# Heads 4 to 7 of an expert layer's queries computed inside its first four expert steps, with eight free tile slots and two accumulators

## The chip, the cores and the metric

The kernel runs on one core of a Trainium2 chip. The metric is the device time of one execution in microseconds. A core has TensorE (PE), VectorE (DVE), ScalarE (ACT) and GpSimd (POOL), which each run their own list of instructions in order and meet at semaphores, SyncE (SP), which here only issues transfers, and 16 DMA engines that all transfers share.

## What is computed

A decoder trunk of two layers over 256 tokens of width 1024. Each layer has a token mixer, a cross attention and an expert layer, the last of which the change touches:

```python
def peer_ffn(x, w_pq, sub_keys, peer_u, peer_v):
    q = jnp.einsum('bsd,dhk->bshk', x, w_pq).reshape(B, S, PEER_HEADS, 2, PEER_HALF)      # 8 heads, 2 x 128
    sc = jnp.einsum('bshpk,hpnk->bshpn', q, sub_keys).astype(jnp.float32)                 # 128 keys each
    s_top, i_top = lax.top_k(sc, PEER_TOPK)                                               # 16 of 128, twice
    cand = (s_top[..., 0, :, None] + s_top[..., 1, None, :])                              # 256 pairs
    f_s, f_pos = lax.top_k(cand, PEER_TOPK)                                               # 16 experts of 16384
    gates = jax.nn.softmax(f_s, axis=-1)
    # for each token and each of its 8 x 16 experts e:
    #   out += gelu(x . peer_u[e]) * gate[e] * peer_v[e]
```

For every token 128 expert rows are fetched, of 1024 values `peer_u` and 1024 of `peer_v`, float32. That is 268 MB per layer.

## The kernel before

**Dense parts.** Weights come as a stream of 29 panels per layer, 128 x 4096 floats (2 MB) each, into two panel slots; SP issues panel k when the panel before the last is used up (lines 350 to 355). A panel is cut into eight pieces of 128 x 512. For each piece ACT writes a rounded copy, `w_hi` (L1261, `highs`), DVE the rest, `w_lo` (L717, `rests`), and PE multiplies both with the split activations, 12 matmuls per piece. There are four piece slots, so ACT may be three pieces ahead of PE. Panels 25 to 28 hold the query weights, two heads each.

**Queries and scores.** `column_panel` (L448, L452, L453) computes two heads per panel. After the first piece of the next panel PE computes the two heads' scores for both row blocks of 128 tokens (L660, `expert_scores`, units `sc0` to `sc7`); ACT copies queries and scores out (L1249). Queries of all heads (`peer_qT`) stand in the arena, the SBUF area that all stages share.

**Choosing experts.** For one head and one row block DVE runs `top_halves` (L813, L816), `top_halves_rest`, `top_halves_second`, `top_pairs`, `top_pairs_second`, `top_lookup` and `top_experts` (L865 to L869). For step 0 these stand between the `rests` of panels 26 and 27. ACT and DVE make the gates (`gate_exps` L1299, `head_gates`).

**Expert steps.** A layer has 16 steps, row block 0 with heads 0 to 7, then row block 1 with the same. A step has 16 tiles, one per chosen expert; a tile is a gather of one row of 2048 floats for each of 128 tokens, issued by POOL (L1550), into one of eight slots. For every tile DVE computes a dot product (L1196), after every second tile ACT makes the two weights (L1505, L1509) and writes each as a diagonal matrix (L1515), and PE multiplies it with the second half of the tile into the accumulator `pair` (L690, two matmuls in the code, four records per tile). That gives the slot back (`tile_used`). After dot products 2 to 8 of a step DVE runs a piece of the choice for the step behind it.

Slots 5 and 6 lie where the split activations are, slot 7 where the keys are, so POOL waits for the last query matmul ahead of tile 5 of a pair of steps (`wait_proj_done(e, l, "pq7")`) and for the last scores ahead of tile 7 (`"sc7"`).

Between the row blocks DVE copies the next block of x into `x_now` (L1222), waits until PE has used all tiles, and adds `pair` to x (L1225); PE waits for that (`acc_free`) before it clears `pair` (L681).

When 252 tiles of a layer are used, SP issues the next layer's parameters and first two panels.

## Time and profile before

| | |
|---|---|
| Median of 3 runs | 2073.5 us (2070.31 to 2073.97) |
| Profiled execution | 2076.43 us, its span 2074.6 us |
| Bytes moved in the span | 670.81 MB, mean 323 GB/s |
| Share of the gathers' queue | 62.5% of 16 engines' span |
| Busy in the span | PE 83%, DVE 68%, ACT 44%, POOL 31% |
| Chain that ended last | PE 42%, DMA 33%, DVE 13%, issue 5%, ACT 4% |
| Mean granted TensorE clock | 0.989 |

The page's line of DMA shares in 40 slices reads nine tenths from slice 9 to 20 and from 29 to 39: the two expert stretches. The dense parts fill the other slices. Times in the rows are microseconds from the start of the span. A row of windows gives a stretch and its length, the busy time of PE, of PE's weight loads, of DVE, ACT and POOL with the number of their instructions, the granted TensorE clock, the DMA share and GB/s. The order of reading is: windows for what is full, groups for what waits, then the timelines of single engines at the start, the middle and the end of an expert stretch.

### The profile page before, as it was taken

The page shows a single profiled execution, that of the slowest core. Times are in us where ns is not written, and L with a number is a line of the kernel's source. Part 1 is how long each engine was busy: PE and PEld are TensorE (multiplying, and loading weights), DVE is VectorE, ACT ScalarE, POOL GpSimd, SP SyncE. Part 2 cuts the span into 40 slices and gives each one's busy share as a digit, 9 for nine tenths or more (in the row PEclk, how much of TensorE's full clock was granted, in tenths as well). Part 3 has the DMA queues.
Part 4 walks back from the last instruction along what each step waited for, and adds up shares of the span by engine and source line. Part 5 has one row for each costly group of instructions (what it writes and reads, how often), then busy time and mean ns, then how long its engine had stood idle before and what let it go on. Part 6 is the DMA issues. An engine that isn't in the chain of part 4 may idle for free.

```text
span 2074.6 us, 23473 instructions
## 1 busy us (share of the span) xinstructions
PE 1712.9 (83%) x6332; PEld 1031.9 (50%) x6336; DVE 1408.0 (68%) x3153; ACT 906.1 (44%) x2237; POOL 642.2 (31%) x529
## 2 busy tenths in 40 slices
PE   8999999977777687777799999998777777777775
PEld 6787988732222232222277879886322222322222
DVE  5578655766776676677666786467677677767766
ACT  5565555433334334333365655554333433433332
POOL 0000000255544455455300000003454544545452
PEclk9999999999999999999999999999999999999999
DMA  7444443699999999999954435347999999999996
GB/s 278 163 183 163 163 183 122 243 418 422 422 422 422 422 396 422 422 422 422 422 216 159 169 146 202 139 163 306 421 422 422 422 422 399 423 422 422 422 422 284
DMA packets 85102, 670.81 MB, mean 323 GB/s; under 512 B 9904, under 2 KB 10032, under 8 KB 11312
## 3 DMA queue, kind: packets, MB, share of 16 engines
q0 software_dynamic: 73728, 536.90, 62.5%
q1 hardware_dynamic: 11168, 132.12, 16.9%
q8 instruction: 36, 0.59, 0.1%
q10 hardware_dynamic: 144, 0.98, 0.1%
q14 instruction: 26, 0.21, 0.0%
HBM read 668.92 MB, written 1.05 MB: 323 GB/s over the span
## 4 chain that ended last, share of the span: by engine, by line
PE 42%; DMA 33%; DVE 13%; issue 5%; ACT 4%; DVEq 1%; ACTq 1%; POOL 0%; POOLq 0%; SPq 0%
DMA arena<-experts,expert 32%; PE pair L690 9%; DVE arena L1196 7%; PE mm L422 7%; PE mm L425 7%; PE mm L426 7%; PE mm L448 3%; PE mm L452 3%; PE mm L453 3%; ACT arena L1515 1%; DVE top_ix L830 1%; ACT weight L1509 1%; PE mm L640 1%; PE pair L618 1%; PE mm L660 1%
## 5 line engine op out<-in xcount | busy, mean ns | idle before, releaser
L690 PE MATMUL pair<-arena 128*128 128x512 f32 x2048 | 954.4, 610 | 315.8 <-ACT arena L1515 315.6
L1196 DVE CUSTOM_DVE_ANT_0 arena<-arena 128x1024 f32<-128x1024 f32 x512 | 627.7, 1226 | 342.7 <-DMA arena<-experts,expert 305.4
L1550 POOL DMA_INDIRECT arena<-experts,expert x512 | 629.3, 1229 | 708.3 <-PE pair L690 565.2
L690 PEld LDWEIGHTS pair<-arena 128*128 128x128 f32 x2048 | 372.7, 191 | 896.2 <-ACT arena L1515 518.9
L717 DVE TENSOR_TENSOR w_lo<-panels,w_hi 128x512 fp32r<-128x512 f32 x464 | 313.3, 690 | 200.4 <-ACT w_hi L1261 198.6
L1261 ACT ACTIVATE w_hi<-panels 128x512 fp32r<-128x512 f32 x464 | 290.5, 631 | 274.5 <-PE mm L422 202.8
L1505 ACT ACTIVATE gelu<-dots 128x2 f32<-128x2 f32 x256 | 52.1, 204 | 745.3 <-DVE dots L1196 745.3
L1527 POOL TENSOR_TENSOR rstd<-var,half 128x2 f32<-128x2 f32 (+2 forms) x13 | 12.7, 976 | 716.4 <-DVE var L709 436.7
L422 PE MATMUL mm<-w_hi,act_hi 128*128 128x512 f32 x512 | 203.5, 397 | 0.0
L425 PE MATMUL mm<-w_lo,act_hi 128*128 128x512 f32 x512 | 201.2, 393 | 0.0
L426 PE MATMUL mm<-w_hi,act_lo 128*128 128x512 f32 x512 | 201.0, 393 | 0.0
L1515 ACT ACTIVATE arena<-consts,weight 128x128 f32<-128x128 f32 x512 | 177.7, 394 | 33.8
L1509 ACT ACTIVATE weight<-gelu,gate 128x1 f32<-128x1 f32 x512 | 122.8, 287 | 17.7
L448 PE MATMUL mm<-act_hi,w_hi 128*128 128x256 f32 x384 | 109.9, 286 | 0.4
L452 PE MATMUL mm<-act_lo,w_hi 128*128 128x256 f32 x384 | 108.6, 283 | 0.0
L453 PE MATMUL mm<-act_hi,w_lo 128*128 128x256 f32 x384 | 108.6, 283 | 0.0
L422 PEld LDWEIGHTS mm<-w_hi,act_hi 128*128 128x128 f32 x512 | 97.4, 190 | 20.5 <-issue 0.6
L426 PEld LDWEIGHTS mm<-w_hi,act_lo 128*128 128x128 f32 x512 | 97.3, 190 | 20.7
L425 PEld LDWEIGHTS mm<-w_lo,act_hi 128*128 128x128 f32 x512 | 97.3, 190 | 20.0
L448 PEld LDWEIGHTS mm<-act_hi,w_hi 128*128 128x128 f32 x384 | 73.6, 192 | 1.4 <-issue 1.4
L452 PEld LDWEIGHTS mm<-act_lo,w_hi 128*128 128x128 f32 x384 | 73.6, 192 | 0.0
L453 PEld LDWEIGHTS mm<-act_hi,w_lo 128*128 128x128 f32 x384 | 73.6, 192 | 0.0
(177 smaller groups left out, 1536.5 us busy)
## 6 DMA issues: line engine op xcount, KB each, us to landing
panels<-stream SPq DMA_DIRECT2D x56, 2048.0 KB, 7.8
arena<-experts,expert POOLq DMA_INDIRECT x512, 12.0
panels<-stream SPq DMA_DIRECT2D x4, 1024.0 KB, 7.3
params<-params_in SPq DMA_DIRECT2D x2, 1728.0 KB, 17.4
arena<-mem_in SPq DMA_DIRECT2D x2, 1024.0 KB, 10.4
arena<-keys_in SPq DMA_DIRECT2D x2, 1024.0 KB, 10.9
x<-x_in SPq DMA_DIRECT2D x1, 1024.0 KB, 5.4
out<-xn SPq DMA_DIRECT2D x2, 512.0 KB, 2.7
```

The costliest lines, as they stand in the source:

```text
L422: ins = e.matmul(ps[b][:, :], hi[:, c, s], wh, start=c == 0, stop=False)
L425: e.matmul(ps[b][:, :], hi[:, c, s], wl, start=False, stop=False)
L426: ins = e.matmul(ps[b][:, :], lo[:, c, s], wh, start=False, stop=c == n - 1)
L448: ins = e.matmul(o, wh[:, s], hi[:, c, :], start=c == 0 and j % 2 == 0, stop=False, skip_group_check=True)
L452: e.matmul(o, wh[:, s], lo[:, c, :], start=False, stop=False, skip_group_check=True)
L453: ins = e.matmul(o, wl[:, s], hi[:, c, :], start=False, stop=c == KC - 1, skip_group_check=True)
L690: ins = e.matmul(pair[:, h * BW:(h + 1) * BW], diag[:, j % SLOTS, :], tiles[j % SLOTS][:, D + h * BW:D + (h + 1) * BW], start=False, stop= ...
L717: e.tensor_tensor(w_lo[:, n % WSLOTS, :], panels[:, k % PSLOTS, i * PIECE:(i + 1) * PIECE], w_hi[:, n % WSLOTS, :].bitcast(F32), ALU.subtr ...
L1196: ins = e.tensor_tensor_reduce(products, x_now, tiles[j % SLOTS][:, 0:D], 1.0, 0.0, ALU.mult, ALU.add, dots[:, s, j:j + 1])
L1261: e.activation(w_hi[:, n % WSLOTS, :], panels[:, k % PSLOTS, i * PIECE:(i + 1) * PIECE], ACT.Copy).then_inc(w_hi_ready, 1)
L1515: e.activation(diag[:, j % SLOTS, :], ident, ACT.Copy, scale=weight[:, s, j:j + 1]).then_inc(diag_ready, 1)
L1550: e.indirect_dma_start(tiles[j % SLOTS], None, experts, bass.IndirectOffsetOnAxis(expert[:, s, j:j + 1], 0)) \
```

## The change

**Queries head by head.** A piece of query weights is now a quarter of one head (two of the eight chunks of 128 rows, the 256 columns of one head), taken from the same panels with a strided view (`half_head`). `query_piece` computes it, 12 matmuls again, always into bank `mm[0]`; ACT copies a head's queries into one buffer of 512 columns (`queries_out`), `head_scores` multiplies it with the keys into `mm[1]`, ACT copies them to `scores` (`scores_out`). Heads 0 to 3 are computed straight (16 pieces), head 0's scores directly behind its fourth piece.

**Choice of step 0.** DVE's choice for step 0 stands together behind the split of piece 6.

**Heads 4 to 7 inside steps 0 to 3.** Step i computes head i + 4: a piece behind tile pairs 0, 2, 4 and 5, the scores behind pair 6. Their panels, 27 and 28, are issued when pieces 7 and 15 are split.

**Eight slots.** Slots are now blocks 0 to 4 and 6 to 8 of 2048 columns; none covers activations or keys, and POOL's two waits are gone. The dot product writes its products over the tile itself and reads `xn` directly; `products` and `x_now` are gone.

**Two accumulators.** Row block 1 has an accumulator of its own in banks 2 and 3; both are added to x after step 15.

```diff
@@ tiles and buffers
-        tiles = [cols(2048 * i, 2048) for i in range(5)] + [cols(A0 + 2048 * i, 2048) for i in range(2)] \
-            + [cols(2048 * 5, 2048)]
+        tiles = [cols(2048 * i, 2048) for i in (0, 1, 2, 3, 4, 6, 7, 8)]
...
+        queries = cols(B0 + 5632, 512)
...
+        sums = [pair[:, :], banks[:, 2 * BW:4 * BW]]
@@ SP
+                    if k > LATE_PANEL:
+                        e.wait_ge(late_panel_in, l * 32 + 16)
+                    if k >= LATE_PANEL:
+                        e.dma_start(panels[:, k % PSLOTS, :], stream[l * PANELS + k]).then_inc(late_panel_in, 16)
                         continue
@@ PE
+                def query_piece(h, quarter):
+
+                    e.wait_ge(w_lo_ready, l * SPLITS + PQ_PANEL * PIECES + h * QUARTERS + quarter + 1)
+                    if quarter == 0 and not (isinstance(h, int) and l * HEADS + h == 0):
+                        e.wait_ge(query_out, l * HEADS + h)
...
+                for h in range(4):
+                    for quarter in range(QUARTERS):
+                        query_piece(h, quarter)
+                        if quarter == 0 and h > 1:
+                            head_scores(h - 1)
+                    if h == 0:
                         e.wait_ge(keys_in_s, l * 16 + 16)
...
+                        head_scores(0)
+                open_sums(0)
+                open_sums(1)
+                head_scores(3)
+
+                with e.Fori(0, 2) as hh:
+                    for s in range(2):
+                        i = hh * 2 + s
+                        for g in range(TOPK // GROUP):
+                            expert_pair(0, i, g)
+                            if g in PIECE_AFTER:
+                                query_piece(i + 4, PIECE_AFTER.index(g))
+                            if g == 6:
+                                head_scores(i + 4)
@@ DVE
+                def expert_dot(b, i, s, j):
+
+                    e.drain()
+                    e.wait_ge(got[j % SLOTS], ((l * STEPS + i) * (TOPK // SLOTS) + j // SLOTS + 1) * 16)
+                    u = tiles[j % SLOTS][:, 0:D]
+                    ins = e.tensor_tensor_reduce(u, xn[:, b, :], u, 1.0, 0.0, ALU.mult, ALU.add, dots[:, s, j:j + 1])
...
+                            expert_dot(0, i, s, j)
+                            next_step(i, s, j, (i + 1) * NB + 1)
+                            if j % GROUP == GROUP - 1 and j // GROUP in PIECE_AFTER:
+                                quarter = PIECE_AFTER.index(j // GROUP)
+                                query_rest(l, i + 4, quarter, half_head(rows, quarter, s))
...
-                    e.drain()
-                    e.tensor_copy(x_now.unsqueeze(1), xn[:, ds(1 - b, 1), :])
-
-                    e.wait_ge(tile_used, SLOTS + l * TILES + b * (TILES // NB) + TILES // NB)
-                    e.tensor_tensor(x[:, ds(b, 1), :], x[:, ds(b, 1), :], pair[:, :].unsqueeze(1), ALU.add)
+                e.drain()
+                for b in range(NB):
+                    e.wait_ge(tile_used, SLOTS + l * TILES + (b + 1) * (TILES // NB))
+                    e.tensor_tensor(x[:, b, :], x[:, b, :], sums[b], ALU.add)
@@ ACT
+                queries_out(0)
+                e.wait_ge(rstd_ready, l * ROOTS + 6)
+                scores_out(0)
+                query_highs(l, 7, 10)
+                gate_exps(l, 0, 0)
+                queries_out(1)
...
+                            if g in PIECE_AFTER:
+                                quarter = PIECE_AFTER.index(g)
+                                query_high(l, i + 4, quarter, half_head(rows, quarter, s))
+                            expert_group(i, s, g)
+                            if g == 6:
+                                queries_out(i + 4)
+                            if g == 7:
+                                scores_out(i + 4)
@@ POOL
-                                if s == 0 and j == 5:
-
-                                    wait_proj_done(e, l, "pq7")
-                                if s == 0 and j == 7:
-
-                                    wait_proj_done(e, l, "sc7")
```

The order of instructions shows two places. The first is DVE's in layer 0 where the choice for step 0 begins (`w_lo` rows are splits of pieces, `scores` lie in the arena). Before:

```order
L717 TENSOR_TENSOR w_lo<-panels,w_hi 128x512 x5
L813 COPY arena<-arena 128x256
L816 MAX top<-arena 128x8 x2
L717 TENSOR_TENSOR w_lo<-panels,w_hi 128x512 x2
L821 MAX_INDEX top_ix<-top,arena 128x8
L822 MATCH_REPLACE arena<-top,arena 128x128
L821 MAX_INDEX top_ix<-top,arena 128x8
L822 MATCH_REPLACE arena<-top,arena 128x128
L717 TENSOR_TENSOR w_lo<-panels,w_hi 128x512 x2
L827 MAX top<-arena 128x8 x2
L830 MAX_INDEX top_ix<-top,arena 128x8 x2
```

With the change, line numbers being those of the new file:

```order
L1233 COPY base<-consts 128x1
L788 TENSOR_TENSOR w_lo<-panels,w_hi 128x512 x3
L891 COPY arena<-arena 128x256
L894 MAX top<-arena 128x8 x2
L899 MAX_INDEX top_ix<-top,arena 128x8
L900 MATCH_REPLACE arena<-top,arena 128x128
L899 MAX_INDEX top_ix<-top,arena 128x8
L900 MATCH_REPLACE arena<-top,arena 128x128
L905 MAX top<-arena 128x8 x2
L908 MAX_INDEX top_ix<-top,arena 128x8 x2
L909 TENSOR_TENSOR arena<-top 128x256
L915 CAST top_ixf<-top_ix 128x32
```

The splits that stood between the operations of the choice are gone from there; nine of them now follow behind it, and the splits of sixteen pieces stand in the steps.

The second is PE's where the expert steps of layer 0 begin. Before:

```order
L660 MATMUL mm<-arena 128x128 x8
L677 UNCONDITIONAL_BRANCH
L677 ISA
L681 MATMUL pair<-zeros 128x512 x2
L683 UNCONDITIONAL_BRANCH
L683 ISA
L690 MATMUL pair<-arena 128x512 x2
L687 REGISTER_ALU
```

With the change:

```order
L714 MATMUL pair<-zeros 128x512 x2
L714 MATMUL mm<-zeros 128x512 x2
L707 MATMUL mm<-arena 128x128 x4
L739 UNCONDITIONAL_BRANCH
L739 ISA
L722 MATMUL pair<-arena 128x512 x2
L720 REGISTER_ALU
L722 MATMUL pair<-arena 128x512 x2
L677 ISA
L688 MATMUL mm<-act_hi,w_hi 128x256
L692 MATMUL mm<-act_lo,w_hi 128x256
L693 MATMUL mm<-act_hi,w_lo 128x256
```

The scores ahead of the steps are those of head 3 alone, both accumulators are cleared in front of them, and behind the first pair of tiles stands the first piece of head 4.

## Rows read from the trace of the kernel before

**Rows 1.** Windows: us, busy by engine, granted clock, DMA share, GB/s; one expert step.

```profile
480.00:519.77 39.77, 29.60 (x64) 11.50 (x64) 27.89 (x69) 13.98 (x45) 19.84 (x17) 1.00 1.01 422
```

**Rows 2.** Groups by line and shape: total busy us, mean ns, idle before with releasers.

```profile
L690 PE MATMUL pair<-arena 128*128 128x512 f32 x2048 | 954.4, 610 | 315.8 <-ACT arena L1515 315.6
L1550 POOL DMA_INDIRECT arena<-experts,expert x512 | 629.3, 1229 | 708.3 <-PE pair L690 565.2 <-issue 114.0 <-DVE expert L869 28.9
L1196 DVE CUSTOM_DVE_ANT_0 arena<-arena 128x1024 f32<-128x1024 f32 x512 | 627.7, 1226 | 342.7 <-DMA arena<-experts,expert 305.4 <-issue 27.7
L717 DVE TENSOR_TENSOR w_lo<-panels,w_hi 128x512 fp32r<-128x512 f32 x464 | 313.3, 690 | 200.4 <-ACT w_hi L1261 198.6
L1261 ACT ACTIVATE w_hi<-panels 128x512 fp32r<-128x512 f32 x464 | 290.5, 631 | 274.5 <-PE mm L422 202.8 <-PE mm L448 70.2 <-issue 1.0
...
L801 DVE TENSOR_TENSOR arena<-arena,row_inv 128x1024 f32<-128x1024 f32 x4 | 4.9, 1226 | 0.3
```

**Rows 3.** Timeline of DVE, layer 0: start us, us, line, operation, idle before with releaser.

```profile
358.85 0.29 DVE L813 COPY arena<-arena 128x256 f32<-128x256 f32 x1 [1.56 <-ACT arena L1249]
...
378.54 0.23 DVE L869 TENSOR_SCALAR expert<-chosen,base 128x16 int32<-128x16 f32 x1
...
396.11 1.22 DVE L1196 CUSTOM_DVE_ANT_0 arena<-arena 128x1024 f32<-128x1024 f32 x1 [0.33 <-issue]
...
397.45 1.22 DVE L1196 CUSTOM_DVE_ANT_0 arena<-arena 128x1024 f32<-128x1024 f32 x1
...
417.17 1.23 DVE L1196 CUSTOM_DVE_ANT_0 arena<-arena 128x1024 f32<-128x1024 f32 x1
```

**Rows 4.** Timeline of POOL, the gathers of both layers.

```profile
379.83 1.16 POOL L1550 DMA_INDIRECT arena<-experts,expert  x1 [29.05 <-issue]
...
396.94 1.21 POOL L1550 DMA_INDIRECT arena<-experts,expert  x1 [10.97 <-issue]
...
406.41 1.86 POOL L1550 DMA_INDIRECT arena<-experts,expert  x1 [5.56 <-PE pair L690]
...
728.60 0.94 POOL L1550 DMA_INDIRECT arena<-experts,expert  x1 [9.29 <-PE pair L690]
...
1407.43 1.16 POOL L1550 DMA_INDIRECT arena<-experts,expert  x1 [28.91 <-DVE expert L869]
```

**Rows 5.** Windows around the start of the expert stretch, layer 0.

```profile
380.00:384.00 4.00, 3.94 (x33) 3.76 (x32) 1.60 (x3) 2.82 (x5) 3.08 (x4) 1.00 0.57 176
396.00:398.00 2.00, 1.94 (x16) 1.66 (x15) 1.78 (x3) 1.08 (x3) 1.06 (x1) 1.00 0.00 0
402.00:404.00 2.00, 2.00 (x3) 0.97 (x4) 1.84 (x11) 1.47 (x6) 0.00 (x0) 0.50 0.94 397
```

**Rows 6.** Timeline of PE, layer 0, query and expert matmuls.

```profile
343.67 0.36 PE L448 MATMUL mm<-act_hi,w_hi 128*128 128x256 f32 x1
...
395.89 0.28 PE L453 MATMUL mm<-act_hi,w_lo 128*128 128x256 f32 x1
...
401.85 16.91 PE L690 MATMUL pair<-arena 128*128 128x512 f32 x32 [2.96 <-ACT arena L1515]
...
434.19 3.70 PE L690 MATMUL pair<-arena 128*128 128x512 f32 x8 [1.27 <-ACT arena L1515]
```

**Rows 7.** Windows around the switch of row blocks, layers 0 and 1.

```profile
720.00:750.00 30.00, 22.79 (x47) 9.71 (x48) 25.13 (x63) 11.48 (x36) 12.29 (x10) 0.89 0.95 376
1740.00:1780.00 40.00, 30.08 (x64) 11.93 (x63) 29.14 (x70) 14.20 (x43) 16.22 (x16) 0.91 0.97 394
```

**Rows 8.** Timeline of DVE, the last dot product of each layer.

```profile
1031.15 1.23 DVE L1196 CUSTOM_DVE_ANT_0 arena<-arena 128x1024 f32<-128x1024 f32 x1 [0.93 <-DMA arena<-experts,expert]
...
2056.32 1.22 DVE L1196 CUSTOM_DVE_ANT_0 arena<-arena 128x1024 f32<-128x1024 f32 x1 [0.83 <-DMA arena<-experts,expert]
```

**Rows 9.** Issues of line 355 on SP in layer 0, from 340 to 420 us.

```profile
L355 SPq DMA_DIRECT2D panels<-stream x2: 328/328/328, 351.2 to 364.8; - x2
```

**Rows 10.** Line 1550: time from a gather's issue to its landing.

```profile
DMA to landing us min/median/max: 5.5/12.0/13.8
```

More of the change, by code:

```diff
@@ new lines, in head_scores @@
+                def head_scores(h):
+                    e.wait_ge(query_out, l * HEADS + h + 1)
+                    if not (isinstance(h, int) and l * HEADS + h == 0):
+                        e.wait_ge(score_out, (l * HEADS + h) * NB)
+                    e.nop(nofuse=True)
+                    for b in range(NB):
+                        for p in range(2):
+                            o = (2 * b + p) * NK
+                            ins = e.matmul(mm[1][:, o:o + NK], queries[:, p * T + b * P:p * T + (b + 1) * P],
+                                           keys[:, ds((2 * h + p) * NK, NK)], start=True, stop=True)
+                    ins.then_inc(score_done, 1)
@@ L1519, in _ @@
+                with e.Fori(0, (STEPS - 4) // 2) as hh:
+                    for s in range(2):
+                        for g in range(TOPK // GROUP):
+                            expert_group(4 + hh * 2 + s, s, g)
             square(L, 0)
```

350 lines of the change are left out of this document (192 added, 158 removed).

## The prediction

> **What bounds the kernel now.** I read the page's split into slices first: DMA stands at nine tenths in two long stretches, one per layer, and these are the expert stretches. One window of 39.77 us in such a stretch [rows 1] shows one step of 16 tiles: DMA share 1.01 at 422 GB/s, PE busy 29.60 us, DVE 27.89, ACT 13.98, POOL 19.84. A tile is 128 rows of 8 KB, 1.049 MB, so 1.049 MB / 422 GB/s = 2.485 us, and 16 x 2.485 = 39.76 us is the whole step. So transfers set the pace, and no engine does. The groups agree: the dot products (L1196) mostly wait for a tile, and POOL waits for PE to give a slot back [rows 2]. What matters in such a stretch is when the stream of tiles starts, how often it runs dry, and how many bytes go in.
>
> Layer 0 has 256 tiles, 256 x 2.485 = 636.2 us. POOL issues the first gather at 379.83 [rows 4]. From 380 to 384 the DMA moves 176 GB/s [rows 5], 0.70 MB or 1.7 us at full rate, so the stream starts in effect at 382.3, 2.5 us after the issue. The last dot product, released by the last landing, is at 1031.15 [rows 8]. 1031.15 - 382.3 = 648.9, so 12.7 us were dry. They lie in two places: after the start, where only five of eight slots may be filled at once (the sixth is issued at 396.94, the ninth at 406.41 [rows 4], and the DMA moves nothing from 396 to 398 [rows 5]); and at the switch of row blocks, where POOL waits 9.29 us for a slot [rows 4] and the window moves 376 instead of 422 GB/s, 3.3 us in 30 [rows 7]. In layer 1 the first gather is at 1407.43 [rows 4] and the last dot at 2056.32 [rows 8]: with the same 2.5 us, 646.4 us of stream, 10.2 dry, of which (422 - 394) / 422 x 40 = 2.7 us at the switch [rows 7].
>
> **The change, part by part.**
>
> *An earlier first gather.* The first query matmul starts at 343.67 and the last ends at 396.2 [rows 6]; between them are 32 pieces of 12 matmuls and six score units, 0.9 us each by the number of their matmuls, so a piece takes (52.5 - 5.4) / 32 = 1.47 us. Before, DVE gets the first scores at 358.85 [rows 3], after eight pieces, a ninth that stands ahead of the scores, and 2.0 us of scores and copy out. Now it is four pieces (5.9 us), 1.0 us to copy the queries out (nothing hides it now, before it lay under the ninth piece) and the same 2.0: 352.6. Choosing the experts then took until 378.8 because 11 splits of weight pieces stood between its operations. Alone it takes what it takes inside a step that has its tiles: 417.17 - 396.11 = 21.1 us for nine dot products and all the choosing, less nine times 1.36, is 8.8, with the ends 9.0 [rows 3]. So the indices are there at 361.6, POOL's 1.1 us behind gives 362.7, 17.1 us before 379.83. In effect the stream starts at 365.2.
>
> *More bytes in the stream.* Panels 27 and 28 (2.10 MB each) are issued at 351.2 and 364.8 before [rows 9], where nothing else runs. Now 27 waits for piece 7, which DVE splits after the choosing, about 362.5, and 28 for piece 15, about 379. Both go into the stream: 2 x 2.10 / 422 = 9.9 us per layer, paid in full. The loads for the next layer stay behind tile 252 on SP's queue and cost what they did.
>
> *Eight slots at once.* Tiles 5 to 7 no longer wait for the query matmuls. The first eight tiles and two panels are 19.9 + 9.9 = 29.8 us of work, enough until 395.0. Against this stands the refill. While DVE chooses, PE runs out of split pieces after piece 6 and idles some 6.5 us; then come nine pieces, with a wait of about 1.1 us for mm[0] to be copied out after each of heads 1 to 3 and 0.9 of scores each. That leads to piece 15 at about 380 and a first dot product at about 380.5 instead of 396.11. At its second tile DVE now waits for a high part that ACT makes only when it has written head 3's scores (383 to 385), so ACT weights the first pair near 388. Before, POOL got the ninth tile out 10.3 us after the first dot product, 4.6 us after the first expert matmul [rows 4, 6]. Now that is 391 to 393, in the stream at 393.5 to 395.5 against 395.0. The tenth to twelfth follow at PE's pace of a pair and a piece, 3.7 + 1.47 = 5.2 us against 4.97 of DMA. I take 2 us dry per layer, between 0 and 6.
>
> One part of it rests on the clock. PE idled 2.96 us before 401.85 [rows 6], the clock granted from 402 to 404 was 0.50, its lower level, and the first 32 expert matmuls took 16.91 us where four times 3.70 is 14.8 [rows 5, 6]: 2.1 us. Here PE idles longer, and twice.
>
> The Trainium skill ("TensorE: Matmul & The Clock Gate", section "HAM oscillation — how this bites in real kernels") says that matmul bursts with waits between them each start at the low clock, and speaks against cutting the queries up like this; the trace agrees for the idle before 401.85. With its price the time is the forecast, without it about 4 us less.
>
> *Pieces and scores inside the steps.* In each of the first four steps PE gets 4 x 1.47 + 0.9 = 6.8 us more: 29.6 + 6.8 = 36.4 of 39.77. DVE gets four splits of 0.69 us [rows 2] and their waits, some 3: 27.9 + 3 = 31, with the gaps 35. ACT gets four conversions of 0.63 us [rows 2] and three copies of about that, 4.5 us on 14. All fit. They lengthen one round of a slot by at most 1.5 (PE) + 0.7 + 0.7 us. A gather takes 12.0 us to land in the median and 5.5 at least [rows 10], so 6.5 us of it is queueing that hides this: cost 0. If that cover were gone, each piece would cost its 1.5 us.
>
> *Two accumulators.* The second row block no longer waits for the first: 3.3 and 2.7 us of dry DMA go. DVE's second add, a pass as wide as a dot product, lies under the last expert matmuls, which it waits for in any case. The copies of x that go were off the path. The dot product that writes over its own tile moves as much data as before; L801, in place and as wide, also takes 1226 ns [rows 2], so 0, at most a few tenths, which the waits of L1196 hide.
>
> **The sum.** Layer 0: 365.2 + 636.2 + 9.9 + 2.0 = 1013.3 against 1031.15, a gain of 17.8. Layer 1: first gather 1407.43 - 17.1 = 1390.3, so 1392.8 + 648.1 = 2040.9 against 2056.32, a gain of 15.4. What follows each last tile is unchanged. Together 33 us. The profiled execution took 2076.4, so 2043.4; it was 2.9 above the median of 2073.5, so 2040.5 for the median.
>
> **Rivals.**
> *No dry time at the refill:* the clock is regained sooner or the first pair is earlier. 4 us less, 2036.5, and up to 5 less again if the choosing and ACT's copies are quicker than I take them: 2031.
> *The slots don't come back in time in the first four steps.* DVE is at 2.6 us per tile while it chooses (21.1 us less two plain dots, over seven tiles [rows 3]), PE at 5.2 per pair in half of the pairs, and the backlog adds up. At half a microsecond per piece, 16 pieces and 2 layers give 16 us: 2056. For it speaks that the steps start with a backlog; against it, 3.4 us of PE time to spare per step.
> *Slower than before: the pieces are on the path.* Should a slot's round in steps 0 to 3 be above 19.9 us, PE and not DMA would set them, and 16 x 1.47 + 4 x 0.9 = 27 us per layer come on top: 2073.5 - 33 + 54 = 2095. It is slower than before once more than six tenths of a piece is exposed. Against it stand the 6.5 us of queueing.
> *It doesn't do what it says:* something holds the first gather to its old place, the panels' bytes come out free again, and only the two accumulators pay: 6 us, 2067.5.
>
> **How the numbers follow.** The forecast with its own spread (2035 to 2048) gets 0.66, the quicker refill below 2035 0.10, the slots late in the first steps (2048 to 2066) 0.17, no earlier gather 0.03, the slower case 0.04. A range of 2031 to 2057 leaves out about 0.15 to 0.2. A measurement tells about 0.2%, 4 us, from no change: faster than 2069.4 0.94, within 0.02, slower 0.04.
>
> **What would show it.** Right: the first gather near 363 and 1390; tiles 0 to 7 issued without a gap; the DMA at 422 GB/s from 366 on, with one dip near 395 of 2 us; no wait of POOL of 9 us in mid layer; the last dot products near 1013 and 2041; steps 0 to 3 39.8 us each, with PE busy 36. Wrong: if steps 0 to 3 are longer than 40 us (rival two or three), if DVE's choosing takes more than 10 us, or if the first dot product comes after 385, which would leave the DMA dry for as long as it is late.

## The result

| | before | after |
|---|---|---|
| median, us | 2073.7 (2070.3 to 2076.9, 4 runs) | 2050.6 (2049.3 to 2054.0, 4 runs) |
| ratio, 95% interval | | 0.9886 [0.9871, 0.9902] |
| profiled execution, us | 2076.4 | 2049.4 |
| its span, granted clock | 2074.6, 0.989 | 2047.6, 0.984 |
| query matmuls start, L0 / L1 | 343.7 / 1371.4 | 340.3 / 1354.5 |
| first gather, L0 / L1 | 379.8 / 1407.4 | 359.4 / 1373.4 |
| last dot product, L0 / L1 | 1031.2 / 2056.3 | 1014.9 / 2029.7 |
| first gather to last dot, L0 / L1 | 651.3 / 648.9 | 655.5 / 656.3 |

23.1 us were gained by the medians; 33 were forecast. The profiled pair shows 27.0, but 4.5 of them lie outside the query and expert stretches (the queries of layer 0 alone start 3.4 us earlier), where the change does nothing. From the start of the queries to the last dot product it gained 12.9 us in layer 0 (687.5 to 674.6) and 9.6 in layer 1 (684.9 to 675.3), 22.5 together, where 17.8 and 15.4 were forecast.

The profile after, in the order of the rows shown of before. First windows: one expert step, which now holds a head's pieces (it answers to [rows 1]), the switch of row blocks in both layers [rows 7], the refill in layer 0, and the last four us of layer 1's stream. Columns as in [rows 1].

```profile
480.00:519.77 39.77, 35.14 (x121) 18.64 (x120) 30.50 (x74) 17.49 (x52) 18.79 (x17) 1.00 1.01 422
720.00:750.00 30.00, 22.62 (x51) 8.80 (x50) 18.57 (x46) 11.23 (x34) 15.76 (x13) 1.00 1.01 422
1740.00:1780.00 40.00, 30.29 (x63) 11.79 (x62) 27.41 (x69) 13.99 (x44) 18.14 (x16) 0.96 1.01 421
384.00:388.00 4.00, 3.36 (x4) 1.51 (x5) 3.60 (x16) 2.00 (x8) 0.00 (x0) 0.50 0.97 406
388.00:392.00 4.00, 4.00 (x16) 2.35 (x15) 3.77 (x13) 0.83 (x3) 1.30 (x2) 0.78 0.87 305
396.00:400.00 4.00, 4.00 (x17) 2.33 (x16) 3.42 (x9) 1.46 (x6) 2.34 (x4) 1.00 0.83 281
2025.00:2027.00 2.00, 1.12 (x3) 0.19 (x1) 1.01 (x2) 1.43 (x5) 0.00 (x0) 1.00 0.41 168
2027.00:2029.00 2.00, 1.61 (x4) 0.87 (x5) 1.54 (x4) 0.63 (x2) 0.00 (x0) 1.00 0.07 29
```

The pieces fit into the step: PE 35.1 of 39.8 us, the DMA at 422 GB/s. The dip at the switch, 376 and 394 GB/s before, is gone. The refill has short dips. The last two lines are new: from 2027 to 2029 the DMA share is 0.07, about one engine of 16, and yet the last dot product at 2029.73 still waits for its tile. That reads as one of the DMA engines running late.

POOL's gathers [rows 4], DVE's choice, first and last dot products [rows 3, 8], and the first expert matmuls [rows 6]:

```profile
359.37 1.16 POOL L1665 DMA_INDIRECT arena<-experts,expert  x1 [13.74 <-issue]
...
368.68 1.43 POOL L1665 DMA_INDIRECT arena<-experts,expert  x1 [0.30 <-issue]
389.20 0.94 POOL L1665 DMA_INDIRECT arena<-experts,expert  x1 [19.09 <-PE pair L722]
...
1403.34 0.93 POOL L1665 DMA_INDIRECT arena<-experts,expert  x1 [19.10 <-PE pair L722]
```

```profile
348.77 0.29 DVE L891 COPY arena<-arena 128x256 f32<-128x256 f32 x1 [2.25 <-ACT arena L1586]
...
358.07 0.23 DVE L947 TENSOR_SCALAR expert<-chosen,base 128x16 int32<-128x16 f32 x1
...
376.00 1.23 DVE L1260 CUSTOM_DVE_ANT_0 arena<-xn,arena 128x1024 f32<-128x1024 f32 x1 [0.23 <-issue]
...
382.28 0.69 DVE L788 TENSOR_TENSOR w_lo<-panels,w_hi 128x512 fp32r<-128x512 f32 x1 [3.70 <-ACT w_hi L1353]
...
1014.91 1.23 DVE L1260 CUSTOM_DVE_ANT_0 arena<-xn,arena 128x1024 f32<-128x1024 f32 x1 [0.89 <-DMA arena<-experts,expert]
...
2029.73 1.23 DVE L1260 CUSTOM_DVE_ANT_0 arena<-xn,arena 128x1024 f32<-128x1024 f32 x1 [0.85 <-DMA arena<-experts,expert]
```

```profile
384.64 6.22 PE L722 MATMUL pair<-arena 128*128 128x512 f32 x8 [5.55 <-ACT arena L1618]
```

Eight gathers go out without a gap from 359.37, the choice takes 9.5 us, and the ninth gather comes 29.8 us after the first in layer 0 and 29.95 in layer 1. All of this is near the forecast. What is not is the length from the first gather to the last dot product: the forecast's sum makes 1013.3 - 362.7 = 650.6 us of it in either layer, and it was 655.5 and 656.3.

### The profile page after: what moved, and what is told of

It reads as the page before. It is cut to its first block, busy times and chain, and to the rows that moved or that the text cites. A ratio compares the mean times of both kernels' runs of the same rounds, so it can differ in the third digit from the quotient of the medians.

```text
span 2047.6 us, 23788 instructions
## 1 busy us (share of the span) xinstructions
PE 1707.5 (83%) x6334; PEld 1036.9 (51%) x6336; DVE 1404.0 (69%) x3147; ACT 895.0 (44%) x2245; POOL 634.5 (31%) x529
## 4 chain that ended last, share of the span: by engine, by line
PE 43%; DMA 30%; DVE 14%; issue 6%; ACT 3%; DVEq 2%; ACTq 1%; POOL 0%; POOLq 0%; SPq 0%
DMA arena<-experts,expert 30%; DVE arena L1260 7%; PE mm L447 7%; PE mm L450 7%; PE mm L451 7%; PE pair L722 6%; PE mm L722 5%; PE mm L476 1%; PE mm L471 1%; PE mm L475 1%; PE mm L688 1%; ACT arena L1618 1%; PE mm L692 1%; PE mm L693 1%; DVE top_ix L908 1%
## 5 line engine op out<-in xcount | busy, mean ns | idle before, releaser
L1260 DVE CUSTOM_DVE_ANT_0 arena<-xn,arena 128x1024 f32<-128x1024 f32 x512 | 628.2, 1227 | 327.2 <-DMA arena<-experts,expert 289.9
L1665 POOL DMA_INDIRECT arena<-experts,expert x512 | 620.7, 1212 | 698.1 <-PE pair L722 326.1
L722 PE MATMUL mm<-arena 128*128 128x512 f32 x1024 | 479.2, 612 | 160.8 <-ACT arena L1618 160.7
L722 PE MATMUL pair<-arena 128*128 128x512 f32 x1024 | 477.6, 612 | 120.0 <-ACT arena L1618 119.9
L722 PEld LDWEIGHTS mm<-arena 128*128 128x128 f32 x1024 | 186.5, 192 | 453.6 <-ACT arena L1618 265.3
L722 PEld LDWEIGHTS pair<-arena 128*128 128x128 f32 x1024 | 188.4, 193 | 379.8 <-issue 191.5
L1346 ACT ACTIVATE w_hi<-panels 128x512 fp32r<-128x512 f32 x400 | 250.2, 632 | 237.4 <-PE mm L447 195.8
L1618 ACT ACTIVATE arena<-consts,weight 128x128 f32<-128x128 f32 x512 | 177.7, 394 | 33.9
L688 PE MATMUL mm<-act_hi,w_hi 128*128 128x256 f32 x256 | 87.5, 342 | 16.0 <-DVE w_lo L788 12.9
L692 PE MATMUL mm<-act_lo,w_hi 128*128 128x256 f32 x256 | 73.3, 286 | 0.0
L693 PE MATMUL mm<-act_hi,w_lo 128*128 128x256 f32 x256 | 73.3, 286 | 0.0
```

The lines of the kernel that those rows point to most:

```text
L688: ins = e.matmul(o, wh[:, w], act_hi[:, c, :], start=c == 0 and j == 0, stop=False, skip_group_check=True)
L692: e.matmul(o, wh[:, w], act_lo[:, c, :], start=False, stop=False, skip_group_check=True)
L722: ins = e.matmul(sums[b][:, h * BW:(h + 1) * BW], diag[:, j % SLOTS, :], tiles[j % SLOTS][:, D + h * BW:D + (h + 1) * BW], start=False, st ...
L1260: ins = e.tensor_tensor_reduce(u, xn[:, b, :], u, 1.0, 0.0, ALU.mult, ALU.add, dots[:, s, j:j + 1])
L1346: e.activation(w_hi[:, n % WSLOTS, :], panels[:, k % PSLOTS, i * PIECE:(i + 1) * PIECE], ACT.Copy).then_inc(w_hi_ready, 1)
L1618: e.activation(diag[:, j % SLOTS, :], ident, ACT.Copy, scale=weight[:, s, j:j + 1]).then_inc(diag_ready, 1)
```

## Experiments

Each kernel is the changed one with one edit, except where its text says otherwise. "Length" is the time from a layer's first gather to its last dot product in the profiled execution; it does not hold the dense part, in which the first gather of layer 0 moved between 358 and 364 us from kernel to kernel with no edit there. Each ratio is to the kernel before on the same chip; the changed kernel's is 0.9886.

| run | ratio [95%] | median, us | before on that chip, us | length L0 / L1 |
|---|---|---|---|---|
| no late panels | 0.9888 [0.9870, 0.9907] | 2054.1 | 2076.9 | 655.1 / 656.3 |
| gathers held | 0.9983 [0.9968, 0.9998] | 2073.6 | 2076.9 | 645.8 / 647.3 |
| more code | 0.9917 [0.9891, 0.9942] | 2060.5 | 2076.9 | 657.5 / 658.8 |
| less VectorE code | 0.9872 [0.9851, 0.9893] | 2048.4 | 2076.9 | 653.4 / 655.4 |
| less code, TensorE too | 0.9877 [0.9852, 0.9902] | 2049.9 | 2077.0 | 653.8 / 655.6 |
| TensorE kept busy | 0.9878 [0.9852, 0.9903] | 2050.6 | 2077.0 | 653.6 / 658.6 |
| all together | 0.9854 [0.9827, 0.9881] | 2046.8 | 2077.0 | 651.6 / 652.9 |
| one accumulator | 0.9897 [0.9873, 0.9921] | 2056.2 | 2077.0 | 657.3 / 657.0 |
| pieces doubled | 0.9983 [0.9971, 0.9995] | 2073.0 | 2075.8 | 664.6 / 668.0 |
| 16 KB transfers | 0.9881 [0.9858, 0.9903] | 2051.3 | 2075.8 | 655.8 / 657.4 |
| more ScalarE code | 0.9894 [0.9872, 0.9917] | 2054.4 | 2075.8 | 655.4 / 656.1 |
| all, one-step loop | 0.9862 [0.9843, 0.9881] | 2046.9 | 2075.8 | 651.3 / 652.1 |

Some lengths hold 1.7 us that no edit put there. TensorE idles 6.5 us while VectorE chooses, and its granted clock is 0.50 when it begins again. In some executions the clock then came back later, so that the next piece of query weights, too, ran at the lower level. The changed kernel's TensorE began again at 358.96; with one accumulator it was at 362.68, and two windows tell them apart (first the changed kernel, then the one with one accumulator):

```profile
362.00:366.00 4.00, 3.34 (x28) 3.37 (x29) 0.69 (x1) 1.71 (x4) 3.21 (x3) 0.95 0.97 414
366.00:370.00 4.00, 3.62 (x17) 3.65 (x18) 0.69 (x1) 0.75 (x2) 3.08 (x4) 0.50 0.98 420
```

The first dot product and the ninth gather then come 1.7 us later after the first gather: in layer 0 with one accumulator, and in layer 1 with more code, with less VectorE code, with less code on TensorE too and with TensorE kept busy.

### The late panels' transfers left out

```diff
                     if k >= LATE_PANEL:
-                        e.dma_start(panels[:, k % PSLOTS, :], stream[l * PANELS + k]).then_inc(late_panel_in, 16)
+                        e.sem_inc(late_panel_in, 16)
                         continue
```

> The changed kernel without the transfers of panels 27 and 28 of each layer (SyncE adds to the semaphore instead; heads 4 to 7 take their queries from whatever the panel slots hold, so the routing of those heads is not the reference's). Theory A (the stream's bytes set the time; the few us lost at its end come from instruction fetches that lie on one DMA engine): 4 panels of 2.10 MB at 422 GB/s are 19.9 us, so about 2050.6 - 19.9 = 2031, and the last 2 us of each layer's stream still show a share near 0.07 for one lagging engine. Theory B (the lag at the end comes from the panels, spread unevenly over the DMA engines): 5 to 7 us more go, about 2025, and the stream ends at full rate. Rival C (the panels fit into gaps that exist anyway): 2046 to 2051.

Rival C: nothing was gained, though 8.4 MB less were moved. The windows at the refill, of this kernel, say why:

```profile
384.00:388.00 4.00, 0.91 (x1) 0.50 (x2) 2.90 (x7) 3.08 (x7) 0.00 (x0) 0.60 0.20 82
388.00:392.00 4.00, 4.00 (x6) 1.59 (x5) 3.77 (x16) 1.90 (x6) 0.35 (x1) 0.55 0.00 0
392.00:396.00 4.00, 4.00 (x19) 2.57 (x18) 3.43 (x14) 1.38 (x5) 1.79 (x2) 1.00 0.69 221
```

From the first gather to the ninth it is still 29.85 us, and with no panels to load the DMA stands still for part of that time: its share is 0.20 from 384 to 388 and nothing from 388 to 392. The panels' 9.9 us a layer, "paid in full" in the forecast, cost nothing as long as the refill takes 29.8 us; nor would a quicker refill alone bring more than the 2 to 3 us that the stream is dry with the panels in it. Two terms of the sum were one: the time to the ninth tile is set by the longer of the two. The lag at the end of the layers stayed (share 0.07 from 2031.91 to 2033.91, the last dot product at 2034.91), so it is not the panels' (theory B falls).

### The gathers held back

```diff
+                e.wait_ge(query_done, l * HEADS + 4)
                 with e.Fori(0, STEPS // 2) as hh:
```

> The changed kernel with one wait more on GpSimd: each layer's first gather waits until the pieces of heads 0 to 3 are through TensorE. That moves the first gather of layer 0 from 359.4 to about 377.5, 18 us; the first late panel (5.0 us of transfer, issued at 358.9) then lands while nothing else runs, and the refill after the first eight tiles (2.7 us dry in the changed kernel) should find its operands ready. The early start theory expects 18 - 5 - 2 = 11 us a layer, so 2050.6 + 22 = 2073, the time of the kernel before. A rival in which the start of the gathers is worth little, because the stream loses the time again at the refill, expects 2052 to 2060.

The early start is the gain: with it taken away 20 of the 23 us go. The first gather was at 383.22 and 1409.84, and the length fell by 9.7 and 9.0 us, since the first late panel then landed ahead of the stream and the ninth gather came 17.6 us after the first.

### More code, and less

The end lag had a candidate. Section 3 of the page, DMA queues with packets and megabytes, of the changed kernel:

```profile
q8 instruction: 39, 0.64, 0.1%
q14 instruction: 36, 0.29, 0.0%
```

Before, queue 14 had 26 packets. The changed kernel has three loops per layer on VectorE and TensorE where there was one, and each loop's code is fetched during the stretch. First the code was made longer, with the same work (VectorE's part; TensorE's and ScalarE's loops were split alike):

```diff
-                for b, first, turns in ((0, 4, 2), (1, HEADS, HEADS // 2)):
+                for b, first, turns in ((0, 4, 2), (1, HEADS, 2), (1, HEADS + 4, 2)):
```

> The changed kernel with the same work in more code: the loop of steps 8 to 15 is written as two loops of two turns on VectorE and TensorE, and ScalarE's loop of steps 4 to 15 as three. Nothing else differs, the order of the instructions on each engine is the same. In the trace of the changed kernel 16 transfers on the queues 8 and 14 (8 and 16 KB, 8.7 us in layer 0, 9.6 us in layer 1) lie in each expert stretch, 8 (4.9 and 4.7 us) in the kernel before. Theory A (they are instruction fetches on one of 16 DMA engines, and the slowest engine sets the stream) expects some 6 to 8 fetches a layer more and 3 to 4 us a layer: 2056 to 2059. Theory B (the end lag is the late panels') and rival C (the fetches are hidden by the slots) expect 2050 to 2052.

Then VectorE's code alone was made shorter:

```diff
-                for b, first, turns in ((0, 4, 2), (1, HEADS, HEADS // 2)):
-                    with e.Fori(0, turns) as hh:
+                with e.Fori(0, 3) as o:
+                    with e.Fori(0, 2) as hh:
...
-                                expert_dot(b, i, s, j)
+                                expert_dot(0, i, s, j)
...
+                    e.drain()
+                    e.tensor_copy(xn[:, 0, :], xn[:, 1, :])
```

> The changed kernel with VectorE's two loops of steps 4 to 7 and 8 to 15 made one (three groups of two turns; after each group row block 1 is copied over row block 0 of the normed rows, as the kernel before did between its row blocks, about 1 us on VectorE). 241 rows of VectorE's program less. Theory A (fetches on one DMA engine count in full): 2 to 3 fetches a layer less, 1 to 1.5 us a layer: 2047.5 to 2049. Theory B and rival C: 2050 to 2051.

The medians lean the way of theory A, with intervals that overlap the changed kernel's (and the layer 1 of both these kernels carries the 1.7 us of the clock). The dot products decide. Tile n's dot product stands in the timeline of DVE, and in a stream without loss 64 tiles take 64 x 2.485 = 159.04 us. Tiles 128, 192 and 240 of layer 0, each the first of a step and released by its landing, in the changed kernel:

```profile
697.36 1.23 DVE L1260 CUSTOM_DVE_ANT_0 arena<-xn,arena 128x1024 f32<-128x1024 f32 x1 [1.24 <-DMA arena<-experts,expert]
...
858.34 1.23 DVE L1260 CUSTOM_DVE_ANT_0 arena<-xn,arena 128x1024 f32<-128x1024 f32 x1 [1.25 <-DMA arena<-experts,expert]
...
977.63 1.23 DVE L1260 CUSTOM_DVE_ANT_0 arena<-xn,arena 128x1024 f32<-128x1024 f32 x1 [1.26 <-DMA arena<-experts,expert]
```

with less VectorE code (tiles 128 and 192):

```profile
696.58 1.23 DVE L1260 CUSTOM_DVE_ANT_0 arena<-xn,arena 128x1024 f32<-128x1024 f32 x1 [0.47 <-DMA arena<-experts,expert]
...
855.62 1.23 DVE L1260 CUSTOM_DVE_ANT_0 arena<-xn,arena 128x1024 f32<-128x1024 f32 x1 [0.47 <-DMA arena<-experts,expert]
```

and with more code (192 and 240):

```profile
860.63 1.23 DVE L1261 CUSTOM_DVE_ANT_0 arena<-xn,arena 128x1024 f32<-128x1024 f32 x1 [1.24 <-DMA arena<-experts,expert]
...
981.86 1.23 DVE L1261 CUSTOM_DVE_ANT_0 arena<-xn,arena 128x1024 f32<-128x1024 f32 x1 [1.26 <-DMA arena<-experts,expert]
```

Changed kernel, 128 to 192: 160.98, which is 1.94 over. With VectorE's loops merged: 159.04, nothing over. From 192 to 240 the stream should take 119.28; the changed kernel takes 119.27, and the one that enters a further VectorE loop at tile 192 takes 121.23, 1.95 over. Layer 1 gives 1.97, -0.01 and 1.99. (One stretch stands apart: layer 1 of the kernel with more code has 0.99 from 128 to 192.) The kernels without late panels and with held gathers, whose VectorE code is the changed kernel's, have 1.95 to 1.99. Three kernels with the same body there scatter more: 2.45 and 3.40 with the 16 KB transfers, 1.04 and 2.12 with doubled pieces, 1.93 and 2.36 with TensorE kept busy.

So entering the further loop body on VectorE costs about 2 us, at a place in the stream that can be named. The rate shows only part of it: from tile 128 to 192 the changed kernel's mean is 420 GB/s, with VectorE's loops merged 422, where 1.94 of 161 us would be 417. The first body after the pieces, steps 4 to 7, shows in tiles 64 to 128: 0.53 over in layer 0 and 1.99 in layer 1. With the loops merged a body is entered there too, and 0.22 and 1.50 remain. From tile 68 on the two kernels agree on a delay of about 1 us in both layers (0.96 and 1.14; merged 0.96 and 0.96); what lies before tile 68 is not explained.

The 2 us are not one delay but two of about 1 us, and layer 1 shows where they arise. Tile 140, its gather and its dot product, in the changed kernel:

```profile
1730.26 0.94 POOL L1665 DMA_INDIRECT arena<-experts,expert  x1 [2.09 <-PE mm L722]
...
1742.94 1.23 DVE L1260 CUSTOM_DVE_ANT_0 arena<-xn,arena 128x1024 f32<-128x1024 f32 x1 [2.22 <-DMA arena<-experts,expert]
```

and with less VectorE code:

```profile
1729.44 0.94 POOL L1667 DMA_INDIRECT arena<-experts,expert  x1 [2.09 <-PE mm L722]
...
1741.14 1.23 DVE L1260 CUSTOM_DVE_ANT_0 arena<-xn,arena 128x1024 f32<-128x1024 f32 x1 [1.26 <-DMA arena<-experts,expert]
```

From issue to dot product it is 12.68 us against 11.70. Measured from tile 128's dot product (1712.14 and 1711.32), the gather was issued at the same time in both kernels, 18.12 us behind it; the tile landed 0.98 late. The same happens once more at tile 161 (12.48 against 11.52). Queue 14 moves two packets between tiles 128 and 192 of the changed kernel, none with the loops merged, and one of the two lies between the dot products of tiles 139 and 140, 1739.49 to 1742.94:

```profile
q14 instruction: 1, 0.01, 0.6%
```

The other lies between those of tiles 160 and 161. So the transfer itself was late, while an instruction packet was moved, and not the slot: a VectorE that gives slots back late would have shown in the time of issue.

### Which code

> As the run with less code on VectorE, and TensorE's two loops of steps 4 to 7 and 8 to 15 made one as well (three groups of four steps, each into a PSUM accumulator of its own, the third in the two banks of the transposes; VectorE adds the three, one add of 1.2 us more than in the changed kernel, ahead of the last one's wait). If the amount of code in the expert stretch sets part of its time, it goes on falling: the trace of the merged VectorE loop had 2.1 and 2.6 us less from the ninth gather to the last dot, and TensorE's loop should give 1 to 2 us a layer more: 2043 to 2046. If only VectorE's own code mattered (its loop entered while it waits), 2048. If the end of a layer loses to the added add, 2050.

TensorE's loops were merged by giving each group of four steps its own accumulator:

```diff
-                with e.Fori(0, 2) as hh:
-                    for s in range(2):
-                        for g in range(TOPK // GROUP):
-                            expert_pair(0, 4 + hh * 2 + s, g)
-
-                with e.Fori(0, HEADS // 2) as hh:
-                    for s in range(2):
-                        for g in range(TOPK // GROUP):
-                            expert_pair(1, HEADS + hh * 2 + s, g)
+                with e.Fori(0, 3) as o:
+                    with e.Fori(0, 2) as hh:
+                        for s in range(2):
+                            for g in range(TOPK // GROUP):
+                                expert_pair(1 + o, 4 + o * 4 + hh * 2 + s, g)
```

Queue 8 lost two packets and nothing was gained: lengths 0.4 and 0.2 us longer than with VectorE's loops alone merged, 0.00 and 0.01 over between tiles 128 and 192. TensorE's fetches cost nothing here. Then ScalarE's, with its loop of steps 4 to 15 as six:

```diff
-                with e.Fori(0, (STEPS - 4) // 2) as hh:
-                    for s in range(2):
-                        for g in range(TOPK // GROUP):
-                            expert_group(4 + hh * 2 + s, s, g)
+                for first in range(4, STEPS, 2):
+                    with e.Fori(0, 1) as hh:
+                        for s in range(2):
+                            for g in range(TOPK // GROUP):
+                                expert_group(first + hh * 2 + s, s, g)
```

> The changed kernel with ScalarE's loop of steps 4 to 15 written out as six pieces of two steps; same instructions in the same order. In the traces so far the stream fell behind in steps of about 1 us some 25 to 40 us after transfers of queue 14 (8 KB instruction fetches), not after those of queue 8: VectorE's merged loop took away two fetches of queue 14 and 2.1 and 2.6 us a layer, TensorE's merged loop took away one of queue 8 and nothing. ScalarE's code grows by 37 KB a layer, 4 to 5 fetches of 8 KB: if those are on queue 14 and each costs 1 us, 9 us: 2058 to 2061. If the loss came from VectorE's own loop entry and not from fetches: 2050 to 2052.

The expectation's main branch was wrong. The median fits its second branch, VectorE's loop entry, better: 2054.4 on a chip where the changed kernel would stand at 2052.1 by its ratio. Queue 14 did get its packets,

```profile
q8 instruction: 39, 0.64, 0.1%
q14 instruction: 45, 0.37, 0.0%
```

and the tiles did not come later for it (128 and 192 of this kernel):

```profile
698.80 1.23 DVE L1260 CUSTOM_DVE_ANT_0 arena<-xn,arena 128x1024 f32<-128x1024 f32 x1 [1.26 <-DMA arena<-experts,expert]
...
859.79 1.23 DVE L1260 CUSTOM_DVE_ANT_0 arena<-xn,arena 128x1024 f32<-128x1024 f32 x1 [1.25 <-DMA arena<-experts,expert]
```

160.99, the same 1.95 over as without; the lengths are those of the changed kernel. (From 192 to 240 layer 0 has 0.39 over, layer 1 nothing.) In layer 1 queue 14 has four packets between tiles 128 and 192 in place of two, and still only tiles 140 and 161 come late. So nine fetches more on queue 14 are nearly free when ScalarE makes them, and the loss goes with VectorE's. One more kernel put small transfers into the stretch by hand:

```diff
+                for n in range(EXTRA):
+                    e.wait_ge(tile_used, SLOTS + l * TILES + (4 + n) * TOPK)
+                    e.wait_ge(extra_in, (l * EXTRA + n) * 16)
+                    e.dma_start(panels[0:1, 0, :], stream[l * PANELS + LATE_PANEL, 0:1, :]).then_inc(extra_in, 16)
```

> The changed kernel with eight transfers more a layer, one after each of steps 4 to 11: 16 KB from one row of a weight panel into one partition, 0.13 MB a layer in all, which spread over 16 DMA engines would be 0.3 us. If each lies on one DMA engine, as an instruction fetch of the same size does (1.0 us in the records of queue 8), and an engine's delay holds up every later tile, 8 us a layer: 2063 to 2067. If they lie on an engine that is not the slowest one, part of that or nothing: 2050 to 2055.

The page counts 32 packets more for the 16 transfers, 8 KB each, and the lengths grew by 0.3 and 1.1 us, not 8. Small transfers don't each hold up the stream by 1 us. What distinguishes VectorE's fetches is open: the packet beside tile 140 took about 0.33 us of one engine (0.6% of 16 engines' 3.45 us), the tile was 0.98 late, and the records don't say on which of the 16 engines a packet lies. That VectorE's fetches lie on an engine that is already the last would fit, and is not shown.

### TensorE kept busy before the first pairs

```diff
                 head_scores(3)
+                for _ in range(10):
+                    open_sums(1)
```

> The changed kernel with 20 more zero products on TensorE (0.2 us each) after the scores of head 3, where it is idle from 379.1 to 384.6 in the trace: it is then busy until about 383.3. Clock theory: the first four pairs, 6.2 us for 8 products at a granted clock of 0.50, run at full clock, and the ninth gather comes 1.5 to 2 us earlier in each layer; since the stream was 2.7 us dry there, all of it counts: 2047 to 2048. Rival: the two late panels fill the stream until then, and the gain is lost at the next wait: 2050 to 2051.

Layer 0 does what the clock theory says. Timeline of PE of this kernel:

```profile
384.83 3.70 PE L722 MATMUL pair<-arena 128*128 128x512 f32 x8 [1.23 <-ACT arena L1620]
```

Eight matmuls in 3.70 us where the changed kernel took 6.22 after 5.55 us without work, at a granted clock of 1.00 in place of 0.50 from 384 to 388. The ninth gather came 28.0 us after the first (29.8), and the length fell by 1.9 us. The Trainium skill ("TensorE: Matmul & The Clock Gate", section "HAM oscillation — how this bites in real kernels") says that a burst after a wait starts cold; the trace agrees, with these two rows. In layer 1 the first eight took 3.70 too, but they began 27.1 us after the first gather (25.4 in the changed kernel), because there the clock had come back later after the choosing; the ninth gather came no earlier (29.86), and tiles 64 to 192 took 5.1 us over the pitch where the changed kernel has 4.0. So the median shows nothing: the clock's price is shown in layer 0 alone.

### Everything together

To the two edits of less code come 16 zero products and `PIECE_AFTER = (1, 3, 4, 5)` for `(0, 2, 4, 5)`, which puts ScalarE's first weights ahead of its first piece.

> All together: less code on VectorE and TensorE (expected 4 to 7 us), 16 zero products ahead of the first expert pairs (1.5 us a layer), and the pieces of heads 4 to 7 after the second, fourth, fifth and sixth group of tiles instead of the first, third, fifth and sixth, so that ScalarE's first group is ahead of its first copy of a piece (the copy and a table load, 1.9 us, leave the path to the ninth gather). The last two share what the refill can give, 2.7 us a layer. Sum: 2050.6 - 5 - 2 x 2.5 = 2040 to 2042. If the refill gives nothing since the stream is full of panels: 2045.

The ninth gather came 26.4 and 26.5 us after the first, and tiles 64 to 128 and 128 to 192 took 159.26 and 159.04 in layer 0 (160.53 and 159.06 in layer 1). Lengths 651.6 and 652.9: the forecast's 650.6, but for 1.0 and 2.3 us. The median is 5 us above the expectation; by the ratio it would be 2043.5 on the chip of the first comparison. Its interval reaches the changed kernel's, so the gain, 0.3% by the ratios, is likely but not shown by the times alone.

The last version has VectorE's merged loop over one step, with the parity in a register (`with e.Fori(0, 2) as s`).

> The run with everything together (2046.8), with VectorE's merged loop of steps 4 to 15 written over one step in place of two (the step's parity is a register; the scores' best, their exponentials and the dots need one copy each, only gates and experts keep two). 6 KB of VectorE's code less in each layer, about one fetch of queue 14: 0.7 to 1 us a layer, 2045 to 2046. If register addresses slow VectorE or fetches of that size do not count: 2047 or more.

Lengths 0.3 and 0.8 us less than with everything together, the median the same: nothing that can be measured.

### One accumulator

```diff
-        sums = [pair[:, :], banks[:, 2 * BW:4 * BW]]
+        sums = [pair[:, :], pair[:, :]]
...
+                e.wait_ge(x_ready, l * 4 + 4)
+                open_sums(1)
```

VectorE adds a row block to x at the end of its steps and no longer after step 15.

> The changed kernel with one accumulator in place of two: TensorE waits at the switch of row blocks until VectorE has added row block 0 to the residual, as in the kernel before. There the switch cost 3.2 and 2.65 us of dry stream in the profile; the add before the last one was on the path at a layer's end for nothing more. Expected 2 x 3 = 6 us: 2056 to 2057. Rival: the slots of eight tiles hide it now: 2050 to 2052.

The median meets the first expectation, but on a chip on which the changed kernel would stand at 2053.3 by its ratio. It is 2.4 us by the lengths and 2.3 by the ratios, whose intervals overlap, not 6. Most of the 2.4 is not the switch's: in layer 0 the ninth gather came 31.6 us after the first in place of 29.8, which is the clock coming back late. The tiles are plainer: from 64 to 192, across the switch, 320.90 and 322.10 us with one accumulator against 320.55 and 322.04 with two, so only 0.4 of the 2.4 lie there. The wait at the switch is back, and VectorE's new loop body is entered at the same place; together they cost hardly more than the body alone, so the two delays overlap. What the second accumulator is worth with VectorE's loops merged, no run shows.

### Pieces doubled

```diff
+                            if not isinstance(h, int):
+                                for n in range(3):
+                                    e.matmul(tp[n % 2][:, 0:T], wh[:, w], act_lo[:, c, :], start=True, stop=True)
```

> The changed kernel with every query piece of steps 0 to 3 doubled on TensorE: 12 more products of 256 columns (0.12 us apart) after each of the four pieces of a step, into a bank that nobody reads. TensorE is busy 36.0 of 40 us there; 5.8 us more a step make 41.9 against the 39.8 us that 16 gathers take. Theory (the pieces are hidden as long as a step's work on TensorE stays below 39.8 us, with 3.7 us to spare): 2.1 us a step over eight steps, less what the end of a step can borrow, so 12 to 18 us: 2063 to 2068. If the pieces are hidden with more room than that (the records overstate TensorE's busy time): 2050 to 2055. If each piece is on the path already, 8 x 5.8 = 46 us: 2097.

20 us by the ratios and 20.8 by the lengths, a little over the theory's 12 to 18: with 5.8 us more on TensorE a step grows by 2.6, so some 3.2 us of cover were there, and the pieces once are hidden. (Only 16.7 of the 20.8 us lie before tile 64, in the steps that hold the pieces, 2.1 a step, which makes the cover 3.7; the rest shows later and is open.) Two windows of this kernel, from step 1 on:

```profile
420.00:460.00 40.00, 38.42 (x165) 23.70 (x164) 29.97 (x72) 15.82 (x46) 21.09 (x16) 1.00 0.99 403
460.00:500.00 40.00, 37.70 (x142) 21.60 (x141) 28.35 (x70) 19.66 (x53) 16.91 (x14) 0.96 0.96 372
```

TensorE is full before its records say so: it stands at 38.4 of 40 and the DMA drops to 403 and 372.

## Why the prediction was right, and where it missed

*An earlier first gather* was right to a few tenths. The first gather of layer 0 is 19.1 us after the first query matmul in place of 36.2, 17.1 as forecast; the choice took 358.07 + 0.23 - 348.77 = 9.5 us (9.0). Holding the gathers back took 20 of 23 us away.

*More bytes in the stream* named the bytes rightly and their price wrongly. The panels' 9.9 us a layer do not add to the refill; they fill the time that it takes. Without them the layer was as long. The forecast had this overlap in the next step, where it set 29.8 us of transfers against the ninth gather, and the sum came out the same; "paid in full" was not a price that leaving them out would give back.

*Eight slots at once* was right for the ninth gather: forecast 28 to 30 us after the first, measured 29.8 and 30.0, dips of about 2.7 us beside the late start of the stream in layer 0. The row that it rests on has the low clock: 6.22 against 3.70 us. But the first four steps as a whole took longer than the sum has it: tile 64's dot product should be at 2.5 + 65 x 2.485 + 9.9 + 2.0 = 175.9 us after the first gather, and was at 178.4 and 177.7. With everything together it was at 176.7 in both, so 1.7 and 1.0 of it go with the refill; the rest is open. Tile 16 was already 1.3 us behind the sum in both layers: the 2 us taken for the dry refill were 1.3 too few.

*Pieces and scores inside the steps*: cost 0 was right, PE 35.1 against 36.4 forecast, with 3.2 to 3.7 us of cover left (3.4).

*Two accumulators* was mis-sized. It was given 3.3 + 2.7 = 6.0 us; undone, it costs 0.4 where the switch is, and 2.4 in all with the clock's share. (The sum adds up what the new stream holds, so this price enters only the rival in which nothing else pays.) The forecast read dry time off windows and took it for delay. In the kernel before, tiles 64 to 192 take 319.84 and 319.70 us against 318.08 without loss: the switch delayed the tiles by 1.8 and 1.6, not by 3.3 and 2.7. In the changed kernel the same tiles take 0.7 and 2.3 us longer than before: the wait went, and VectorE's new loop body came in its place.

*The sum* failed in what it leaves out. It takes the 256 tiles at 2.485 us each once the refill is over. In the kernel before that holds after the switch (tiles 192 to 240 in 119.29 us, 0.01 over). In the changed kernel tiles 64 to 255, which should take 191 x 2.485 = 474.6, took 477.1 and 478.6. Of these 2.5 and 4.0 us, 1.94 and 1.97 are the body entered at the switch, as merging it showed; 0.53 and 1.99 lie between tiles 64 and 128, where steps 4 to 7 enter theirs, which is shown by the place alone and only for about 1 us a layer. The change part by part had no term for the code that the change adds. With the 2.5 and 1.8 us of the first four steps they make 10.8 us, the miss of 33.2 against 22.5.

The measured 2050.6 lies outside the forecast's own spread (2035 to 2048). It falls into the band that was given to the slots coming back late in the first steps (2048 to 2066), whose mechanism is not what happened. That the wider range held it is in part luck: it had room for another loss of about the same size.

The rivals: the quicker refill didn't come by itself; the slower slots in the first four steps and the pieces on the path didn't happen (422 GB/s from 480 to 519.77, and from tile 16 to tile 65 the distance from the sum grew by 0.8 us in layer 0 and by nothing in layer 1, where 8 a layer were priced); and the change did what it says.

## What to carry to other kernels

In a stretch that transfers bound, follow the n-th tile and not only the rate: a mean of 420 in place of 422 GB/s hid delays of 2 us that stood plainly in the pitch of the dot products. Compare a late tile's time of issue and of landing in two kernels: it tells a late transfer from a late slot. Work that is written out in a new loop can have a price where it is entered, even if no engine is busier: here about 2 us for the body that VectorE enters at the switch. And before a transfer is charged to the stream, ask what the stream would wait for without it.

## What was not expected of the hardware

- A further loop body on VectorE (a loop of two steps with their choice of experts) delayed the tiles by 1.94 to 1.99 us after its entry at the switch, in four kernels and both layers. It came in two delays of about 1 us, in layer 1 at tiles 140 and 161, which were issued in time and landed late while queue 14 moved an instruction packet of about 0.33 us. A TensorE body did not delay anything, and five more on ScalarE with nine more packets on queue 14 hardly did. Why is open.
- The delay showed only in part in the rate (420 in place of 422 GB/s) and in a longer tail: in the last four us of layer 1's tiles the share was 0.12 and then 0.04, with VectorE's loops merged 0.60 and then 0.08, each time with the last tile still outstanding.
- After 6.5 us without work TensorE's clock came back one piece later in some executions than in others, which made 1.7 us of difference to the ninth gather.
- 16 KB from one row into one partition went as two packets of 8 KB, and eight of them a layer cost 0.3 and 1.1 us.
